# One-tile steps behind the norms of an encoder trunk in fp32, with the second tile's stream columns on VectorE

### Which function is being tuned?

```python
D_MODEL, SEQ, DEC_BATCH, DEC_SEQ, D_FF, CONV_K = 1024, 256, 8, 16, 2816, 31   # fp32
def _layer_norm(x, g, b):
    mu = jnp.mean(x, axis=-1, keepdims=True)
    var = jnp.mean(jnp.square(x - mu), axis=-1, keepdims=True)
    return (x - mu) * lax.rsqrt(var + LN_EPS) * g + b
def _modulate(x, shift, scale):
    return x * (1 + scale[:, None, :]) + shift[:, None, :]
def _swiglu(h, w_gate, w_up, w_down):
    return (jax.nn.silu(h @ w_gate) * (h @ w_up)) @ w_down
# two layers; mix is a convolution module in layer 0 (two products, a depthwise convolution of
# 31 taps and a norm of its own between them), attention in layer 1 (keys and values from x)
h = _modulate(x, shift[:, 0], scale[:, 0]);  f1 = _swiglu(h, ...)
x = _layer_norm(ALPHA * x + 0.5 * gate[:, 0, None, :] * f1, ln_g[l, 0], ln_b[l, 0])
h = _modulate(x, shift[:, 1], scale[:, 1]);  mix = ...
x = _layer_norm(ALPHA * x + gate[:, 1, None, :] * mix, ln_g[l, 1], ln_b[l, 1])
h = _modulate(x, shift[:, 2], scale[:, 2]);  f2 = _swiglu(h, ...)
x = _layer_norm(ALPHA * x + 0.5 * gate[:, 2, None, :] * f2, ln_g[l, 2], ln_b[l, 2])
```

### What was edited?

Behind every norm the steps on VectorE, ScalarE and GpSimd go tile by tile (PARTS); only the first modulation, ahead of any norm, keeps the pairs (START_PARTS). Tile 1's stream columns are modulated on VectorE, as tile 0's were. `lead` waits for each tile from the second feed-forward stage on. In norm 2 GpSimd's sums end one tile earlier, and TensorE adds that tile's part by matmuls. The taps of the last convolution tile are loaded from SyncE's queue, ahead of three pieces of modulation weights, and not from ScalarE's. The load of ScalarE's square root table in `projected` stands one step earlier. In the last norm, tiles 3 to 7 have their mean subtracted by TensorE (identity matmuls of the tile and of the negated mean, in five banks), and VectorE only scales them out of PSUM.

```diff
--- before.py
+++ after.py
@@ -99,7 +99,8 @@
 N_PAR = PAR["_end"][1]
 
 
-PARTS = ((0, 1), (1, 1), (2, 2), (4, 2), (6, 2))
+START_PARTS = ((0, 1), (1, 1), (2, 2), (4, 2), (6, 2))
+PARTS = tuple((k, 1) for k in range(D // P))
 
 
 C_ID, C_ONES, C_SELH, C_MP, C_MS, C_HEAD = 0, 128, 256, 512, 640, 656
@@ -327,12 +328,15 @@
         MODS = [(-1, 0, V_L0, False), (0, 1, V_L0 + 3, False), (2, 2, V_L0 + 6, False),
                 (3, 3, V_KV, True), (3, 3, V_L1, False), (4, 4, V_L1 + 3, False), (5, 5, V_L1 + 6, False)]
 
+        LAST_MEANS, LAST_BANKS = 3, (0, 1, 2, 3, 7)
+        VECTOR_STREAMS = 2
         FIRST_STREAMS = {0: 1, 2: 2, 3: 3, 4: 5, 5: 6}
 
         M_S0, M_S1, M_PW2, M_S2, M_KV, M_S3, M_S4, M_O, M_S5 = range(9)
         FFN_M = [M_S0, M_S2, M_S3, M_S5]
         FFN_U = [U_FFN0, U_FFN1, U_FFN2, U_FFN3]
         FFN_LN = [0, 3, 4, 6]
+        SUMMED = [KT - 1 if n == 2 else KT for n in range(7)]
         CENTERED, CENTERED_POOL = (0, 2, 6, 8, 10, 14), (0, 2, 2, 4, 6, 6)
         FFN_SUB = [0, 2, 3, 5]
 
@@ -359,6 +363,10 @@
 
             return (ap[:, q:q + SEQ],
                     ap[:, HIST + SEQ:UROW].rearrange("p (b t) -> p b t", b=DB)[:, :, q:q + DS])
+
+        def sums_before(n):
+
+            return sum(SUMMED[:n]) - 3 * n
 
         def over_tokens(ap, k):
 
@@ -513,8 +521,12 @@
                     piece(B_CONV_GAP[2], 0)
             conv_tile(KT - 1)
             sp.wait_ge(w_used, U_PW2)
-            for s, kq in ((0, 2), (0, 3), (1, 0), (1, 1), (1, 2), (1, 3)):
+            for s, kq in ((0, 2), (0, 3), (1, 0)):
                 piece(B_CONV_GAP[s], kq)
+            sp.wait_ge(cv_mm, KT - 2)
+            load_taps(sp, KT - 1)
+            for kq in range(1, 4):
+                piece(B_CONV_GAP[1], kq)
             sp.wait_ge(cv_mm, KT - 1)
             for kq in range(1, 4):
                 piece(B_CONV_GAP[2], kq)
@@ -620,7 +632,7 @@
                 if k == 2:
                     g.tensor_tensor(zs[:], z[:, 1, :], z[:, 2, :], ALU.add).then_inc(ys_done, 1)
                 elif k > 2:
-                    pool.wait_ge(ys_done, 5 * n + k - 2)
+                    pool.wait_ge(ys_done, sums_before(n) + k - 2)
                     g.tensor_tensor(zs[:], zs[:], z[:, k, :], ALU.add).then_inc(ys_done, 1)
 
             def add_square(n, k):
@@ -629,14 +641,14 @@
                 if k == 1:
                     g.tensor_tensor(sqs[:], sqb[:, 0], sqb[:, 1], ALU.add).then_inc(sqs_done, 1)
                 else:
-                    pool.wait_ge(sqs_done, 6 * n + k - 1)
+                    pool.wait_ge(sqs_done, sums_before(n) + n + k - 1)
                     g.tensor_tensor(sqs[:], sqs[:], sqb[:, k % 2], ALU.add).then_inc(sqs_done, 1)
 
             def sums(n):
 
                 for q in ((0,) if n in (2, 5) else (0, 2, 3)):
                     center(n, q)
-                for k in range(1, KT - 1):
+                for k in range(1, SUMMED[n] - 1):
                     add_tile(n, k)
                     add_square(n, k)
 
@@ -646,9 +658,9 @@
                 dst = kv32 if mi in (3, 4) else h32
                 if mi > 0:
                     pool.wait_ge(ab_done, mi)
-                for k0, nk in PARTS:
+                for k0, nk in PARTS if mi else START_PARTS:
                     ks = slice(k0, k0 + nk)
-                    if k0 == 0 and FIRST_STREAMS.get(n) == mi:
+                    if k0 < VECTOR_STREAMS and FIRST_STREAMS.get(n) == mi:
                         continue
                     if mi == 0:
                         pool.wait_ge(ab0_done, k0 // 2 + 1)
@@ -777,13 +789,17 @@
                     act.wait_ge(y0_done, n + 1)
                 else:
                     act.wait_ge(z_ready, 2 + KT * n + k + 1)
+                if k == 0 and n == 3:
+                    act.wait_ge(var_ok, n)
                 if k >= 2:
-                    act.wait_ge(sqs_done, 6 * n + max(1, k - 2))
+                    act.wait_ge(sqs_done, sums_before(n) + n + max(1, k - 2))
                 a.activation(sqb[:, k % 2], z[:, k, :], ACT.Square).then_inc(sq_done, 1)
 
             def mean_square(n, following=None):
                 act.wait_ge(mt_done, n + 1)
                 a.activation(mS[:], MEAN[:, 0:T], ACT.Copy).then_inc(ms_done, 1)
+                if n == 6:
+                    a.activation(cS[:], MEAN[:, 0:T], ACT.Copy, scale=-1.0).then_inc(ms_done, 1)
                 act.wait_ge(vr_done, n + 1)
                 a.activation(vC[:, 1], vC[:, 1], ACT.Sqrt, bias=eps[:, 0:1]).then_inc(sd_done, 1)
                 if following is not None:
@@ -879,8 +895,6 @@
                 if d > 3:
                     square(1, d - 4)
             square(1, KT - 4)
-            act.wait_ge(cv_mm, KT - 2)
-            load_taps(act, KT - 1)
             square(1, KT - 3)
             square(1, KT - 2)
             square(1, KT - 1)
@@ -900,11 +914,12 @@
                 for d in range(KT):
                     if d > 1:
                         square(n_ln, d - 1)
+                    if d == KT - 1:
+                        a.preload_act_table(ACT.Sqrt)
                     refill(u + RING + d, d % RING)
                     if d == 1:
                         shift(n_ln)
                         square(n_ln, 0)
-                a.preload_act_table(ACT.Sqrt)
                 square(n_ln, KT - 1)
                 mean_square(n_ln, ACT.Silu)
 
@@ -996,7 +1011,7 @@
             ffn(3)
             for k in range(KT):
                 c = 6 * KT + k
-                act.wait_ge(zn_done, KT * 6 + max(k + 1, 2 * (k // 2) + 2 if k > 1 else 0))
+                act.wait_ge(zn_done, KT * 6 + k + 1)
                 op = a.activation(z[:, k, :], z[:, k, :], ACT.Identity, bias=pcol("ln_b", c), scale=pcol("ln_g", c))
                 if k % 2:
                     op.then_inc(y_done, 1)
@@ -1080,39 +1095,46 @@
                 dve.wait_ge(rs_done, n + 1)
                 scaled(0, 1)
                 if n in FIRST_STREAMS:
-                    first_streams(n, FIRST_STREAMS[n])
+                    first_streams(n, FIRST_STREAMS[n], 0)
                 mean_out(1, 1)
                 scaled(1, 1)
                 if h:
                     if gap:
                         dve.wait_ge(a_mm, last_in("HL", gap) if any(PLACES[s][1][0] in "HL" for s in gap) else 2)
                     rest(*h, 0, 1)
-                mean_out(2, 2)
-                scaled(2, 2)
-                if h:
+                    if n in FIRST_STREAMS:
+                        first_streams(n, FIRST_STREAMS[n], 1)
+                    mean_out(2, 1)
+                    scaled(2, 1)
                     rest(*h, 1, 1)
-                mean_out(4, 2)
-                scaled(4, 2)
-                if h:
-                    rest(*h, 2, 2)
-                mean_out(6, 2)
-                if h:
-                    rest(*h, 4, 2)
-                scaled(6, 2)
-                if h:
-                    rest(*h, 6, 2)
+                    mean_out(3, 1)
+                    scaled(3, 1)
+                    for k in range(4, KT):
+                        mean_out(k, 1)
+                        rest(*h, k - 2, 1)
+                        scaled(k, 1)
+                    rest(*h, KT - 2, 1)
+                    rest(*h, KT - 1, 1)
+                else:
+                    mean_out(2, 1)
+                    scaled(2, 1)
+                    for k in range(LAST_MEANS, KT):
+                        dve.wait_ge(c_mm, 7 + k - LAST_MEANS + 1)
+                        v.tensor_tensor(z[:, k, :], bank[LAST_BANKS[k - LAST_MEANS]][:, 0:T], rstd[:], ALU.mult)\
+                            .then_inc(zn_done, 1)
                 for s, out in zip(gap, (ADB, second, MEAN)):
                     modulation(s, out)
 
-            def first_streams(n, mi):
-
-                dd = streams((kv32 if mi == 3 else h32)[:, 0:1, SEQ:T])
+            def first_streams(n, mi, k):
+
+                dd = streams((kv32 if mi == 3 else h32)[:, k:k + 1, SEQ:T])
                 dve.wait_ge(ab_done, mi)
-                dve.wait_ge(zn_done, KT * n + 1)
-                v.tensor_tensor(dd, streams(z[:, 0:1, SEQ:T]), over_tokens(Am[:, mi % 2, 0:1, 1:NG], 1), ALU.mult)\
+                dve.wait_ge(zn_done, KT * n + k + 1)
+                v.tensor_tensor(dd, streams(z[:, k:k + 1, SEQ:T]), over_tokens(Am[:, mi % 2, k:k + 1, 1:NG], 1),
+                                ALU.mult)\
                     .then_inc(hs1_done, 1)
-                dve.wait_ge(hs1_done, KT * mi + 1)
-                v.tensor_tensor(dd, dd, over_tokens(Bm[:, mi % 2, 0:1, 1:NG], 1), ALU.add).then_inc(hs_done, 1)
+                dve.wait_ge(hs1_done, KT * mi + k + 1)
+                v.tensor_tensor(dd, dd, over_tokens(Bm[:, mi % 2, k:k + 1, 1:NG], 1), ALU.add).then_inc(hs_done, 1)
 
             def prepare_first(pair):
 
@@ -1480,7 +1502,7 @@
                 for k in range(together if together > 1 else 0, KT - 2):
                     if k in before:
                         before[k]()
```

(26 more changed lines are left out.)

### Where does the old version spend its time?

One profiled execution on the slowest core, in us unless ns is written; L12 is line 12 of the kernel. 1 busy time (PEld: TensorE's weight loads), 2 busy tenths in 40 slices (PEclk: granted clock), 3 DMA queues, 4 the chain that ended last, 5 costly groups with the idle time before them and its releaser, 6 DMA issues.

```text
span 1621.4 us, 30943 instructions
## 1 busy us (share of the span) xinstructions
PE 1568.0 (97%) x12430; PEld 1489.0 (92%) x12430; DVE 790.1 (49%) x1185; ACT 591.5 (36%) x872; POOL 249.6 (15%) x272
## 2 busy tenths in 40 slices
PE   6999999999999999999999999999999989999996
PEld 5999999988798999999888999999997789999996
DVE  3433335565487434344654434345557684444444
ACT  3433333342155333333343433333346444333332
POOL 1100002240334000012230000002252051000121
PEclk9999999999999999999999999999999999999998
DMA  9545456469972554556417555556556723333441
GB/s 367 179 158 191 171 205 240 154 227 280 293 299 87 189 178 170 191 195 226 156 53 248 184 190 172 180 196 245 191 206 239 270 92 129 122 126 120 139 143 39
DMA packets 86747, 301.65 MB, mean 186 GB/s; under 512 B 10784, under 2 KB 14160, under 8 KB 85328
## 3 DMA queue, kind: packets, MB, share of 16 engines
q1 hardware_dynamic: 83296, 294.09, 52.3%
q10 hardware_dynamic: 3360, 6.26, 1.4%
HBM read 283.31 MB, written 6.32 MB: 179 GB/s over the span
## 4 chain that ended last, share of the span: by engine, by line
PE 88%; DVE 5%; ACT 2%; issue 2%; DMA 2%; POOL 1%; SPq 1%; ACTq 0%; DVEq 0%; POOLq 0%
PE bank L1462 71%; PE bank L1470 6%; PE bank L1499 3%; PE bank L1690 2%; PE bank L1630 2%; DMA land<-ADA 1%; DVE z L1061 1%; DVE z L1054 1%; PE bank L1779 1%; DVE hL L1152 1%; DVE wL L1019 1%; PE bank L1748 1%; PE bank L1726 0%; DMA taps<-cw_d 0%; ACT wH L763 0%
## 5 line engine op out<-in xcount | busy, mean ns | idle before, releaser
L763 ACT ACTIVATE wH<-raw 128x1024 fp32r<-128x1024 f32 x328 | 346.0, 1058 | 506.3 <-PE bank L1462 466.5
L1462 PE MATMUL bank<-hH,wH 128*128 128x384 f32 x1496 | 504.6, 337 | 0.9 <-DVE wL L1019 0.9
L1462 PE MATMUL bank<-hH,wL 128*128 128x384 f32 x1496 | 500.3, 334 | 0.0
L1019 DVE TENSOR_TENSOR wL<-raw,wH 128x1024 fp32r<-128x1024 f32 x328 | 415.0, 1291 | 174.5 <-ACT wH L763 171.5
L1462 PE MATMUL bank<-hL,wH 128*128 128x384 f32 x1496 | 499.8, 334 | 0.0
L1462 PEld LDWEIGHTS bank<-hH,wH 128*128 128x128 f32 x1496 | 280.8, 188 | 8.1 <-issue 7.3
L1462 PEld LDWEIGHTS bank<-hL,wH 128*128 128x128 f32 x1496 | 280.9, 188 | 0.4
L1462 PEld LDWEIGHTS bank<-hH,wL 128*128 128x128 f32 x1496 | 280.8, 188 | 0.0
L1197 DVE TENSOR_TENSOR tmp<-sg,bank 128x384 f32<-128x384 f32 x88 | 48.8, 554 | 444.2 <-PE bank L1462 423.0
L1462 PE MATMUL bank<-hidH,wH 128*128 128x384 f32 x704 | 237.4, 337 | 0.0
L1462 PE MATMUL bank<-hidH,wL 128*128 128x384 f32 x704 | 235.3, 334 | 0.0
(11 more groups left out here) (209 smaller groups left out, 1517.2 us busy)
## 6 DMA issues: line engine op xcount, KB each, us to landing
raw<-W SPq DMA_DIRECT2D x328, 512.0 KB, 3.8
araw<-ADA SPq DMA_DIRECT2D x88, 512.0 KB, 6.2
land<-ADA SPq DMA_DIRECT2D x16, 512.0 KB, 15.2
gapE<-ADA SPq DMA_DIRECT2D x16, 512.0 KB, 4.1
KTb<-kt_d SPq DMA_DIRECT2D x8, 1024.0 KB, 7.2
Vb<-v_d SPq DMA_DIRECT2D x8, 1024.0 KB, 5.2
gapH<-ADA SPq DMA_DIRECT2D x12, 512.0 KB, 6.2
gapL<-ADA SPq DMA_DIRECT2D x12, 512.0 KB, 5.0
```

Source lines behind the costliest of these rows:

```text
L763: a.activation(wH[:, slot, :], raw[:, slot, :], ACT.Copy).then_inc(w_hi, 1)
L1019: v.tensor_tensor(wL[:, slot, :], raw[:, slot, :], wH[:, slot, :].bitcast(F32), ALU.subtract)\
L1462: op = mm(out, tile_w(w, slot, k), m[:, k0 + k, :], start=start and k == 0 and q == 0, stop=stop and k == nk - 1 and q == 2)
```

### How long did it take before?

| | before |
|---|---|
| time, median of 3 runs | 1627.47 us (1623.56 to 1629.12) |
| profiled execution | 1623.21 us, span 1621.4 us, granted clock 0.995 |
| busy | PE 97%, DVE 49%, ACT 36%, POOL 15% |
| idle ahead of the first matmul of a product in `lead` (L1470, hH with wH, 232 of them) | 13.3 us, of which 10.6 us behind DVE's hL (L1152) |
| chain that ended last | PE 88%, DVE 5%, ACT 2%, POOL 1% |

### Faster or slower?

Run time went down by 1.0%.

| | before | after |
|---|---|---|
| time, median | 1625.51 us (1623.51 to 1629.12, 4 executions) | 1609.68 us (1607.84 to 1609.73, 4 executions) |
| ratio | | 0.9897 (95% interval 0.9875 to 0.992) |
| profiled execution, span, granted clock | 1623.21 us, 1621.4 us, 0.995 | 1609.71 us, 1607.9 us, 0.996 |
| busy PE, DVE, ACT, POOL | 97, 49, 36, 15% | 98, 50, 37, 16% |

A forecast was written before the change was run, and what follows sets the result against it. The prediction took TensorE, busy for nearly the whole span, as the bound, with only the waits at the seven norms to win. Leads 8, convolution 1, next norm 1 and end 2 summed to 12 us: 1615.5 us, range 1611 to 1622.

The forecast's parts named there:

- The third tile comes about 2 us earlier at the first norm: First norm: with single tiles tile two's remainder is ready near 334.4 us, TensorE waits about 0.3 us, about 2 us less.
- The first products behind all norms give 8 us, with 10.6 us as the cap: Products behind the norms: shorter leads give 8 us in all, capped by 10.6 us of idle behind hL.
- The amount taken off for GpSimd: Behind the norms: GpSimd needs about 1.7 us a tile against 2.07 us of products and may give a little back.
- The sum was taken off the median: Whole kernel: gains of 8 + 1 + 1 + 2 = 12 us, for a predicted time of 1615.5 us.
- About 1 us at the convolution: Convolution: last taps land 7.79 us after release, holding TensorE some 3 us; GpSimd's sums let only about 1 us back.
- About 1 us at the next norm: Norm after the convolution: tile six's sum of squares, ending at 491.40 us, sets the statistics; 1 us more comes back.
- About 2 us at the end: End of the last norm: without five mean subtractions and the pairing, last scaling and ScalarE's last pair come about 2 us earlier.
- The way to the other side: Five norms: GpSimd's single tiles take 2.5 us or more, some 3 us lost at each, about 1633 us; no chance given.

### Why the kernel became faster by more than was forecast

The main cause: single tiles behind the norms end TensorE's wait for the third tile. With only the pairs put back (and tile 1's streams on GpSimd) the changed kernel took 1621.91 us in place of 1609.68 us: 12.2 us of the 15.8 us. Beside that kernel the kernel before took 1627.46 us (1625.51 us beside the changed kernel), so the other parts, the last norm, the sums of norm 2, the taps' queue and the table load, are worth some 5.6 us together; of these only the sums were tried alone. TensorE's waits for the remainder tiles (hL, kvL) were 12.6 us in the trace before, 2.5 us after, and 12.7 us again with the pairs.

The forecast of 1615.5 us was 5.8 us too high: 4.3 us of that since its sum was taken off a median of 1627.47 us and not off the profiled execution of 1623.21 us, from which the sum was read, and 1.5 us since the two profiles differ by 13.5 us and not by 12 us. That the sum came so close is luck: the first products behind the norms gave 4.8 us more than forecast, the convolution 3.5 us less.

Point by point:

- **The third tile comes about 2 us earlier at the first norm.** Right in mechanism, and in size partly by luck. The prediction followed the tile through VectorE, GpSimd and ScalarE and put its remainder 4.45 us behind the first tile's products; measured 4.41 us, with its products at 4.47 us, and at 6.72 us before. Two misses cancel: GpSimd was done with the tile 2.86 us behind the first products in place of about 3.35 us, and ScalarE's rounding and VectorE's remainder then took 1.55 us in place of about 1.1 us. The stage became 1.97 us shorter.
- **The first products behind all norms give 8 us, with 10.6 us as the cap.** This step failed in size: 12.8 us in the two traces, more than the cap, with all six stages shorter (1.97, 1.78, 3.32, 2.26, 1.46, 1.97 us). The cap of 10.6 us was one row of the waits. Of that row 2.3 us stood elsewhere and stayed, and norm 3's wait of 2.0 us stood in a row of its own, since the tensor there is called kvL and not hL; so 10.3 us of waits stood behind the norms, and all but 0.15 us went. The amount taken off for GpSimd was not needed: it was thought to take about 1.7 us a tile, from steps of 0.59 and 1.00 us; in the trace after the change its two steps behind norm 0 took 0.40 to 0.66 us and 0.60 us, and TensorE's 2.07 us a tile covered them. And the lower clock that followed the wait behind norm 2 in the trace before, 14.3 us for products that take 12.8 us at a clock of 1.00, was not seen, as only the wait itself was counted. Some 1 us of the 12.8 us, most of it behind norm 1, is in neither the listed waits nor that clock, and its source stays open.
- **The sum was taken off the median.** This step failed too. The 12 us came from one profiled execution of 1623.21 us and were subtracted from a median of 1627.47 us. Over 28 later executions the kernel before took 1622.97 to 1630.86 us, and the longer ones show the lower mean granted clock: 0.996 at 1622.97 us, 0.990 at 1630.86 us. The changed kernel took 1607.84 to 1609.73 us. So a median of before holds some 2 to 4 us that its profile does not show, and they go as well. What brings them stays open. The waits for the third tile are not shown to be it: with only the pairs put back the mean clock was 0.994 to 0.998 over nine executions, above most of the kernel before, and with ten extra products of TensorE in each wait, where the clock was 1.00 behind all five norms, the kernel gained 5.9 us on the kernel before in place of 5.6 us.
- **About 1 us at the convolution.** Wrong. The taps landed 8.84 us after their release from SyncE's queue and 7.79 us from ScalarE's, and TensorE waited 3.5 and 3.4 us. In four other traces with SyncE's queue they landed after 7.6 to 9.3 us. The 16 DMA engines were busy throughout (share 1.01 to 1.03) in both, which fits that the issuing queue didn't matter. The Trainium skill, page "DMA: Bandwidth & Descriptors", section "Issuing engines are not separate DMA queues", says that DMAs of different issuing engines run on the same 16 engines and interleave; the trace agrees, with these times to landing. In the profile after, this stretch was 2.5 us longer, 1.3 us of it since the clock was 0.78 over the last taps. In the six traces with SyncE's queue the stretch took 22.0 to 25.0 us, against 21.9 us in the one before.
- **About 1 us at the next norm.** Right for the two traces: 0.84 us from the last product to the first one, as TensorE no longer waits 1.5 us for GpSimd's sums. With that part alone undone the kernel took 1609.76 us, so the end-to-end time doesn't show it.
- **About 2 us at the end.** Right: from the last product to the end of the span 16.24 us became 13.90 us, with five scalings in 2.41 us straight out of PSUM in place of five subtractions and five scalings. This was read from the traces and not tried alone.
- **Not in the forecast:** norm 5's statistics no longer wait 1.0 us for the last square behind a table load of ScalarE; from the last product to the first one 8.83 us became 7.95 us. This, too, was not tried alone.
- **The way to the other side**, GpSimd too slow on single tiles, did not come: VectorE's mean, scaling and remainder, about 1.83 us a tile (0.47, 0.68 and 0.68 us), set the pace, under TensorE's 2.07 us.

That tile 1's stream columns moved to VectorE brought nothing that can be seen: with single tiles and these columns back on GpSimd the kernel took 1610.06 us. With pairs it was 1623.6 us with them on VectorE against 1621.91 us with them on GpSimd.

### What carries over to other kernels?

A stage that reads tiles in order should get them in the grain in which it reads: if the engine in front of it can make a tile in less time than the stage spends on one (here 1.83 us against 2.07 us), pairs only delay the first of the two. When waits are added up for a bound, look for the same wait under every name that the tensor has, and take out the waits that stand where the change doesn't reach. A sum read from one profile is taken off that profiled execution's time; off a median that lies above it, it gives another forecast. And a short wait of TensorE can cost more than its length, through the clock, in some traces and not in others (here 1.6 us on top of a wait of 1.8 us).

### What did the runs show of the hardware?

- The clock fell behind waits for the third tile of the same 1.8 us at some norms and not at others: behind norm 2 in the trace before and in one with pairs (0.92 over the stage), behind norms 3 and 4 in the other (0.92 each), and at none of these norms in the three traces with single tiles, nor in the one with the waits filled. A wait of 1.5 us for GpSimd's sums ahead of norm 2's statistics left the clock at 1.00 behind it in one trace. The Trainium skill, page "TensorE: Matmul & The Clock Gate", section "Part 1: The HAM clock gate", says that the clock has two levels, 1.2 and 2.4 GHz, set by how busy the engine has lately been; the traces agree on the two levels, with products that started 0.32 us apart right behind a wait and 0.17 us apart after that. What decides between one norm and the next no run here shows.
- The same at the convolution: over the products behind a wait of 2.6 to 3.5 us for taps the clock was 0.73 to 0.78 in four of the six traces with the taps on SyncE's queue, and it was 1.00 in the other two and in the trace before, behind waits of 2.5 to 3.5 us.
- GpSimd's addition on 128x128 took 1.00 us in one place (tile 1 behind norm 0, before the change, with a step of VectorE on a pair beside it) and 0.60 us in another (behind norm 0 after it, beside VectorE's steps on single tiles).
